# The residual kept token by feature in a two-block transformer kernel

## The chip, the cores and the metric

One core of one Trainium2 chip runs the whole kernel. The metric is device time in microseconds (us) of one execution; the figure before is the median of three runs, and one further execution was recorded by the hardware profiler. The trace gives every instruction's start and duration on the five engines, what it waited for, the DMA queues, and the clock that TensorE was granted.

## The reference

512 tokens of 1024 features pass through three blocks, all in float32.

- Layer 0: a gated convolution beside a chunked state-space mixer, projected out, then `x = layer_norm(ALPHA*x + mix)`, then a convolutional feed-forward (1024 to 2 x 2816, down to 1024), then `x = layer_norm(ALPHA*x + ffn)`.
- Layer 1: forgetting attention, projected out, the same layer norm, the same feed-forward, the same layer norm.
- A last block: `h = rmsnorm(x)`, differential attention and sparse attention on `h`, merged and projected out into `x = x + ...`, then `x = x + relu(rmsnorm(x) @ w_up)**2 @ w_down` with 4096 hidden features.

A layer norm needs, for each token, mean and variance over its 1024 features, and then a gain and an offset for each feature. A root-mean-square norm needs the mean square alone and has a gain only.

```
def layer_norm(x, g, b):
    mu = mean(x, -1); var = mean(square(x - mu), -1)
    return (x - mu) * rsqrt(var + LN_EPS) * g + b
```

## The kernel before

Activations are stored feature by token: a tile is 128 features (partitions) by 512 tokens, eight tiles make the residual X. Each float32 matrix product is made of three: activations and weights are split into a high part (rounded by ScalarE) and a low part (the difference, by VectorE), and high x high, low x high and high x low are accumulated in PSUM (mm3). Weights come as a stream of units of 512 KB. For each unit SP issues the DMA into one of two RAW buffers, ScalarE makes WH (hi, line 148), VectorE makes WL (lo, line 153), and TensorE runs 24 matmuls of 128x128 by 512 columns. hi of a unit waits until the unit two places before it in the stream has left TensorE (semaphore unit_done); TensorE waits for lo_ready; SP waits for lo_ready too before it refills RAW. ring_step names a unit by body and place and prepares the unit two places later.

A program order is written out by hand for each engine as a list of stages (plan). At the end of a stage each engine drains and raises stage_end, and mostly waits for all four; a stage marked AHEAD lets TensorE run on without waiting.

Down projections (out0b, down0, foxout, down1, out2, mdna) run in kmajor_pe: a unit holds two 128-row slices of the weight matrix and 512 of its 1024 output features, the weight block is the stationary operand, 512 tokens move, and the eight PSUM banks hold eight feature tiles. Bank 0 to 3 fill in the even units, 4 to 7 in the odd ones. mdnb alone already has tokens on the partitions (last_down_pe), as its sum is written to the output.

After out0b, down0, foxout and down1 comes a layer norm (ln_pe, ln_act, ln_dve, ln_pool). Features lie on partitions, so TensorE sums them with matmuls against a block of ones (fold_pe, line 553): VectorE adds residual and PSUM for eight tiles (line 624), TensorE sums, ScalarE evacuates, a second product spreads the mean (line 567), VectorE subtracts it (line 630), ScalarE squares (line 591), TensorE sums the squares, a product with single columns turns the variance so that tokens lie on partitions (line 575), ScalarE takes the root (line 595), VectorE the reciprocal (line 613), and a product with a diagonal spreads the factor (line 579). Then tile by tile: VectorE scales (line 638), GpSimd applies gain and offset into X (line 648), ScalarE makes the high part XH (line 608), VectorE the low part XL (line 643). The first unit pair of the next stage takes the tiles as they come. fill_pe (line 559) runs matmuls without use meanwhile. After down1 the same is done for an RMS norm behind the layer norm.

Each up-to-down step (up0 to down0, up1 to down1, mupa to mdna, mupb to mdnb) begins with a wait for the up projection's PSUM banks, and after the first two units TensorE waits for stage_end of the up stage. out2 has its norm's factor applied later: relu squared makes it a factor per token behind the last projection, so mupa starts from X times the gain; the squares are summed by TensorE between mupa's first units (square_sum_pe). In mupb VectorE adds mdna's eight banks, scaled per token, to X (add_banks), and TensorE turns the eight tiles of X for the output (residual_turn_pe, line 2945).

Of the kernel before, what the change touches and what calls it, by code (L numbers as in the profile page):

```python
# [27 lines left out]
P = 128  # L28
# [22 lines left out]
def build(nc, A, out):  # L51
# [65 lines left out]
    X = place("X", [P, KT, SEQ])  # L117
# [192 lines left out]

    def ring_step(fn, e, name, i, u):
# [34 lines left out]
    XT = a_("XT", 0, [P, NC_, DM])  # L346
    PROW = a_("PROW", 16, [P, 5, P])
    SWR = a_("SWR", 20, [P, KT, 80])
    su = sems("su", "xa xb r0 r1 par bc small ident tr evd eva hi xl sw zero")
# [97 lines left out]
    def setup_act(act):  # L447
# [21 lines left out]
    def setup_dve(dve):  # L469
        def out_of_psum(f):  # L470
            dve.wait_ge(su.tr, f + 1)
            dve.tensor_copy(X[:, f, :], PS[:, 2 + f % 6, :]).then_inc(su.evd, 1)

        def low(f):
            dve.wait_ge(su.hi, f + 1)
            if f % 2:
                dve.wait_ge(su.eva, f // 2 + 1)
            dve.tensor_tensor(XL[:, f, :], X[:, f, :], XH[:, f, :], ALU.subtract).then_inc(su.xl, 1)
        out_of_psum(0)
        out_of_psum(2)  # L480
# [58 lines left out]
    def normed(pe, s):

        return lambda k: pe.wait_ge(s.xl, s.at.xl + k + 1)

    FOLD = 1.0 / (64 * DM)

    def fold_pe(pe, bank, tile, ready, done, n=2):
        w = P // n
        for j in range(KT // n):  # L550
            ready(j)
            for hh in range(n):
                last = pe.matmul(PS[w * hh:w * hh + w, bank, :], ONES[:, 0:w], tile(n * j + hh), start=j == 0,
                                 stop=j == KT // n - 1)
            done(j, last)

    def fill_pe(pe, n):
        for _ in range(n):
            pe.matmul(PS[:, 5, :], WH[:, 0, 0:P], WH[:, 0, 512:1024], start=True, stop=True)

    def ln_pe(pe, s):
        def summed(j, last):
            if j == 1:
                last.then_inc(s.sum, 1)
        fold_pe(pe, 0, lambda m: X[:, m, :], lambda j: pe.wait_ge(s.res, s.at.res + 4 * j + 4), summed, 4)
        pe.wait_ge(s.ev, s.at.ev + 1)
        pe.matmul(PS[:, 1, :], ONES[:, :], LT[:, 2, :], start=True, stop=True).then_inc(s.mean, 1)
        ssq_pe(pe, s, 2)

    def ssq_pe(pe, s, nth=1, bufs=SQ):  # L570
        fold_pe(pe, 0, lambda m: LT[:, bufs[m % len(bufs)], :], lambda j: pe.wait_ge(s.sq, s.at.sq + 2 * j + 2),
                lambda j, last: last.then_inc(s.ssq, 1))
        pe.wait_ge(s.ev, s.at.ev + nth)
        for c in range(NC_):
            last = pe.matmul(PS[:, 6, c:c + 1], LT[:, 2, c * P:(c + 1) * P], ONES[:, 0:1], start=True, stop=True)
        last.then_inc(s.var, 1)
        fill_pe(pe, 5)
        pe.wait_ge(s.dg, s.at.dg + 1)
        pe.matmul(PS[:, 7, :], ONES[:, :], LT[:, 4, :], start=True, stop=True).then_inc(s.bc, 1)
        fill_pe(pe, 8)  # L580

    def evac_act(act, s, bank, nth, scale=FOLD):
        act.activation(LT[:, 2, :], PS[:, bank, :], ACT.Copy, scale=scale).then_inc(s.ev, 1)

    def square_act(act, s, ready, nth, eps, bufs=SQ):
        n = len(bufs)
        for m in range(KT):
            ready(m)
            if m >= n:
                act.wait_ge(s.ssq, s.at.ssq + (m - n) // 2 + 1)  # L590
            act.activation(LT[:, bufs[m % n], :], X[:, m, :], ACT.Square).then_inc(s.sq, 1)
        act.wait_ge(s.ssq, s.at.ssq + 4)
        evac_act(act, s, 0, nth)
        act.wait_ge(s.var, s.at.var + 1)
        act.activation(LT[:, 3, 0:NC_], PS[:, 6, 0:NC_], ACT.Sqrt, bias=EPS[:, eps:eps + 1]).then_inc(s.std, 1)

    def root_table_act(act):
        act.activation(LT[:, 3, 8:9], EPS[:, 0:1], ACT.Sqrt)

    def ln_act(act, s, g, b, split=True):  # L600
        root_table_act(act)
        act.wait_ge(s.sum, s.at.sum + 1)
        evac_act(act, s, 0, 1, 2 * FOLD)
        square_act(act, s, lambda m: act.wait_ge(s.cent, s.at.cent + m + 1), 2, 0)
        if split:
            for m in range(KT):
                act.wait_ge(s.tmp, s.at.tmp + m + 1)
                act.activation(XH[:, m, :], LT[:, SQ[m % 4], :], ACT.Identity, bias=PCOL[:, b + m:b + m + 1],
                               scale=PCOL[:, g + m:g + m + 1]).then_inc(s.hi, 1)

    def rstd_dve(dve, s):
        dve.wait_ge(s.std, s.at.std + 1)
        dve.reciprocal(LT[:, 3, 4:4 + NC_], LT[:, 3, 0:NC_])
        dve.drain()
        dve.tensor_tensor(LT[:, 4, :].rearrange("p (c t) -> p c t", c=NC_), IDF[:, :].unsqueeze(1).to_broadcast([P, NC_, P]),
                          LT[:, 3, 4:4 + NC_].unsqueeze(2).to_broadcast([P, NC_, P]), ALU.mult).then_inc(s.dg, 1)
# [2509 lines left out]
```

## Time and profile before

| | us |
|---|---|
| median of three runs | 2607.63 (2607.08 to 2611.69) |
| the profiled execution | 2612.01 |
| its span, first to last instruction | 2610.2 |
| TensorE matmuls, busy | 2515.4 (96%) |
| VectorE, busy | 1373.6 (53%) |
| ScalarE, busy | 982.5 (38%) |
| GpSimd, busy | 188.1 (7%) |

The mean granted clock of TensorE over the span is 0.987 of full speed. Matmuls are pipelined and their ends are modelled, so a start-to-start distance says more than a duration: two matmuls of 512 columns follow each other at 0.227 us, while each is shown as 0.39 us long. "Idle before, releaser" says how long the engine stood and whose signal ended it.

### The profile page before, as it was taken

What the parts mean: (1) busy time and instruction counts of PE and PEld (TensorE: products, weight loads), DVE (VectorE), ACT (ScalarE), POOL (GpSimd) and SP (SyncE); (2) the same over time, 40 slices, a digit from 0 to 9 for tenths busy, and PEclk for the clock granted to TensorE, in tenths of its full rate; (3) what the DMA queues carried; (4) which work ended last, traced back from release to release, by engine and by line L of the source; (5) the groups of instructions that cost most, each with busy time, mean ns of one, the idle gap of its engine ahead of it and who ended that gap; (6) DMA issues with size and microseconds to landing.
All of it is one profiled execution on the core that took longest, in us unless ns stands there. A gap on an engine that the chain in (4) does not pass through costs nothing. (4 is left out here: it accounts for less than half of the span.)

```text
span 2610.2 us, 34010 instructions
## 1 busy us (share of the span) xinstructions
PE 2515.4 (96%) x12200; PEld 1977.0 (76%) x12200; DVE 1373.6 (53%) x1975; ACT 982.5 (38%) x1727; POOL 188.1 (7%) x338
## 2 busy tenths in 40 slices
PE   8999999999999999999999899899998999999999
PEld 6877786888886876688888587678886558788787
DVE  6655436777424344577742567736555664542532
ACT  4333424333213244343321434624334652431331
POOL 0000001000001022100000100300101540000000
PEclk9999999999999999999999999999999999999999
DMA  4222222333222320233322132042222002333233
GB/s 130 81 71 73 81 89 70 97 96 96 91 97 57 96 65 17 65 97 96 96 97 96 44 98 89 1 136 73 81 73 65 1 1 89 89 96 95 83 91 103
DMA packets 277343, 206.62 MB, mean 79 GB/s; under 512 B 12100, under 2 KB 233969, under 8 KB 277233
## 3 DMA queue, kind: packets, MB, share of 16 engines
q1 hardware_dynamic: 270465, 198.64, 25.9%
q10 hardware_dynamic: 6768, 6.51, 0.7%
q8 instruction: 70, 1.15, 0.2%
q14 instruction: 40, 0.33, 0.0%
HBM read 203.02 MB, written 2.10 MB: 79 GB/s over the span
## 5 line engine op out<-in xcount | busy, mean ns | idle before, releaser
L153 DVE TENSOR_TENSOR WL<-RAW,WH 128x1024 fp32r<-128x1024 f32 x362 | 443.6, 1225 | 860.7 <-ACT WH L148 854.7
L148 ACT ACTIVATE WH<-RAW 128x1024 fp32r<-128x1024 f32 x362 | 383.1, 1058 | 1117.2 <-PE PS L162 858.2
L160 PE MATMUL PS<-XH,WH 128*128 128x512 f32 x1568 | 619.0, 395 | 11.7 <-DVE LT L2782 4.0
L162 PE MATMUL PS<-XH,WL 128*128 128x512 f32 x1568 | 612.1, 390 | 0.0
L161 PE MATMUL PS<-XL,WH 128*128 128x512 f32 x1568 | 611.9, 390 | 0.0
L160 PEld LDWEIGHTS PS<-XH,WH 128*128 128x128 f32 x1568 | 295.5, 188 | 78.6 <-issue 11.9
L162 PEld LDWEIGHTS PS<-XH,WL 128*128 128x128 f32 x1568 | 295.2, 188 | 62.4
L161 PEld LDWEIGHTS PS<-XL,WH 128*128 128x128 f32 x1568 | 295.5, 188 | 60.7 <-issue 1.0
L157 PE MATMUL PS<-WH,XH 128*128 128x512 f32 x416 | 165.9, 399 | 5.5 <-DVE CPOS L2550 2.7
L159 PE MATMUL PS<-WL,XH 128*128 128x512 f32 x416 | 163.9, 394 | 0.0
L158 PE MATMUL PS<-WH,XL 128*128 128x512 f32 x416 | 163.7, 393 | 0.0
L160 PE MATMUL PS<-FH,WH 128*128 (+1 forms) x352 | 137.2, 390 | 3.3 <-ACT UP L777 3.3
L162 PE MATMUL PS<-FH,WL 128*128 (+1 forms) x352 | 136.9, 389 | 0.0
L161 PE MATMUL PS<-FL,WH 128*128 (+1 forms) x352 | 136.9, 389 | 0.0
L648 POOL TENSOR_SCALAR X<-LT,PCOL 128x512 f32<-128x512 f32 x32 | 32.9, 1034 | 1216.9 <-DVE LT L638 1216.1
L1538 DVE TENSOR_REDUCE NM<-PS 128x2 f32<-128x1024 f32 (+3 forms) x128 | 101.6, 817 | 12.3 <-PE PS L1438 11.8
L157 PEld LDWEIGHTS PS<-WH,XH 128*128 128x128 f32 x416 | 79.3, 191 | 24.5 <-issue 4.5
L1588 POOL TENSOR_SCALAR PN<-PN,RW,GT 128x512 f32<-128x512 f32 (+3 forms) x128 | 76.2, 607 | 228.5 <-DVE RW L1548 228.3
L159 PEld LDWEIGHTS PS<-WL,XH 128*128 128x128 f32 x416 | 79.1, 190 | 16.9
L158 PEld LDWEIGHTS PS<-WH,XL 128*128 128x128 f32 x416 | 79.4, 191 | 16.1
L781 ACT ACTIVATE UT<-UT 128x512 f32<-128x512 f32 x44 | 27.8, 632 | 138.4 <-DVE UT L808 138.4
L160 PEld LDWEIGHTS PS<-FH,WH 128*128 128x128 f32 x352 | 66.1, 188 | 17.5 <-ACT UP L777 4.1
(503 smaller groups left out, 3685.4 us busy)
## 6 DMA issues: line engine op xcount, KB each, us to landing
RAW<-in_ffn_w_up SPq DMA_DIRECT2D x88, 512.0 KB, 3.7
RAW<-in_w_in SPq DMA_DIRECT2D x60, 512.0 KB, 3.5
RAW<-in_ffn_w_down SPq DMA_DIRECT2D x44, 512.0 KB, 3.5
RAW<-in_sc_ssm_w_in SPq DMA_DIRECT2D x42, 512.0 KB, 3.6
RAW<-in_w_mlp_up SPq DMA_DIRECT2D x32, 512.0 KB, 3.9
RAW<-in_w_mlp_down SPq DMA_DIRECT2D x32, 512.0 KB, 3.6
RAW<-in_fox_w_in SPq DMA_DIRECT2D x24, 512.0 KB, 3.6
RAW<-in_sc_ssm_w_out SPq DMA_DIRECT2D x16, 512.0 KB, 3.6
```

The costliest lines, as they stand in the source:

```text
L148: act.activation(WH[:, slot, :], RAW[:, slot, :], ACT.Copy).then_inc(hi_ready, 1)
L153: dve.tensor_tensor(WL[:, slot, :], RAW[:, slot, :], WH[:, slot, :], ALU.subtract).then_inc(lo_ready, 1)
L157: pe.matmul(o, ah, wh, start=first, stop=False)
L158: pe.matmul(o, al, wh, start=False, stop=False)
L159: return pe.matmul(o, ah, wl, start=False, stop=last)
L160: pe.matmul(o, wh, ah, start=first, stop=False)
L161: pe.matmul(o, wh, al, start=False, stop=False)
L162: return pe.matmul(o, wl, ah, start=False, stop=last)
L648: pool.tensor_scalar(X[:, m, :], LT[:, SQ[m % 4], :], PCOL[:, g + m:g + m + 1], PCOL[:, b + m:b + m + 1], ALU.mult, ALU.add).then_inc(s.px, 1)
L781: act.activation(UT[:, u, :], UT[:, u, :], ACT.Silu).then_inc(s.silu, 1)
L1538: last = dve.tensor_reduce(NM[:, col:col + 2], PS[:, 2 * (i % 2):2 * (i % 2) + 2, c0:c0 + n], AX, ALU.max, negate=True)
L1588: pool.tensor_scalar(p, p, RW[:, col:col + 1], 1.0 if gate is None else gate(t, hh, qb), ALU.mult, ALU.mult)
```

## The change

- X is now 4 chunks of 128 tokens (partitions) by 1024 features. It is loaded so from the input; setup makes XH and XL straight from the PSUM turn.
- All down projections, and out0a, use the activations as the stationary operand and 512 weight columns as the moving one (rows_pe). The number of matmuls and their size stay. rows_pe is written out straight; kmajor_pe kept most of down0, down1 and mdna in a hardware loop. The last four units are reordered (rows_unit): both units that finish the first 512 features come before both that finish the second. In the last pair the work goes by chunk, so that the PSUM banks of the second half are done one after the other. The first unit uses the four banks that the stage before did not use (lead), so its start has no wait for them; the second unit waits for stage_end.
- A layer norm per chunk: VectorE adds residual and PSUM half by half and takes bn_stats of each half; bn_aggr gives mean and variance, ScalarE the root, VectorE reciprocal and shift, ScalarE applies both to the chunk (VectorE does half of the last chunk).
- TensorE then turns X into feature tiles (turn_tile: four transposes for a tile), four tiles before the next stage's first matmul and four between its first matmuls (tiles_pe). VectorE applies gain and offset out of PSUM (TT), ScalarE makes XH, VectorE XL.
- The residual itself gets its gain and offset on GpSimd in the stage that follows (residual_pool), with the rows of gain and offset spread over partitions by two DMAs, issued by ScalarE at the start of each down stage.
- The two weight-low parts of the next stage's first two units are made by GpSimd (last_low_pool) after out0b, down0, foxout and out2.
- After down1: gain and offset on X by GpSimd for two chunks, by VectorE for two; squares with a running sum on ScalarE, root, reciprocal, a scaled copy HT, which is turned.
- out2 adds rows, turns them tile by tile, and squares are summed on ScalarE beside mupa's units. mdna's sums are added to X as rows on VectorE, the first half before mupb begins; mupb and mdnb have no turning and no add of their own left.

```diff
-    X = place("X", [P, KT, SEQ])
+    X = place("X", [P, NC_, DM])
+    def rows_unit(name, p):
+        n = size[name][1]
+        q = p - 2 * (n - 2)
+        return (p // 2, p % 2) if q < 0 else (n - 2 + q % 2, q // 2)
+    def first_tiles_pe(pe, s, lead, fills):
+        pe.wait_ge(s.z, s.at.z + 1)
+        fill_pe(pe, (lead + 3) % 8, fills[0])
+        pe.wait_ge(s.z, s.at.z + NC_ - 1)
+        pe.wait_ge(s.stat, s.at.stat + NC_)
+        for f in range(4):
+            turn_tile(pe, s, X, f, range(NC_ - 1))
+        pe.wait_ge(s.z, s.at.z + NC_ + 1)
+        for f in range(4):
+            turn_tile(pe, s, X, f, (NC_ - 1,))
+        fill_pe(pe, 2, fills[1])
+    def second_halves_dve(dve, s, lead, wait):
+        for c in range(NC_ + 1):
+            if c < NC_:
+                add_half(dve, lead, 1, c, wait)
+            if c:
+                dve.wait_ge(s.root, s.at.root + c)
+                dve.reciprocal(RSTD[:, c - 1:c], SDEV[:, c - 1:c])
+            dve.drain()
+            if c:
+                dve.tensor_scalar(SHIFT[:, c - 1:c], MEAN[:, c - 1, 0:1], RSTD[:, c - 1:c], -1.0, ALU.mult,
+                                  ALU.mult).then_inc(s.rst, 1)
+            if c < NC_:
+                half_stats(dve, 1, c)
+                dve.drain()
+                dve.bn_aggr(MEAN[:, c, :], STAT[:, 12 * c:12 * c + 12]).then_inc(s.stat, 1)
+    def chunks_act(act, s, name, cols):
+        for c in range(NC_):
+            root_act(act, s, c)
+            if c == 2:
+                split_at(hi, act, name, 1)
+            unit_var_act(act, s, c, cols if c == NC_ - 1 else DM)
+            if c == 1:
+                split_at(hi, act, name, 2)
+    def residual_pool(pool, s, GB, n):
+        pool.wait_ge(s.turned, s.at.turned + KT)
+        pool.wait_ge(gb, 32 * n)
+        for c in range(NC_):
+            pool.tensor_tensor(X[:, c, :], X[:, c, :], GB[:, 0, :], ALU.mult)
+            pool.drain()
+            pool.tensor_tensor(X[:, c, :], X[:, c, :], GB[:, 1, :], ALU.add)
+        pool.drain()
+    def rows_pe(pe, name, ah, al, lead, behind=False, tail=None, fresh=True, arrives=None):
...
+        def begin(p):
+            i, u = rows_unit(name, p)
+            pe.wait_ge(lo_ready, first[name] + p + 1)
+            if behind and i == 0 and u == 1:
+                pe.wait_ge(stage_end, 4 * passed["pe"])
...
+        for cs in ((0, 1), (2,), (3,)):
+            for q in (p + 1, p + 2):
...
+    def last_low_pool(pool, name):
+        pool.wait_ge(lo_ready, first[name] + 2 * size[name][1])
+        for back in (2, 1):
+            split_at(lo, pool, name, back)
```

After down1 (down1_norms), TensorE and ScalarE:

```diff
+            pe.wait_ge(n.z, n.at.z + 1)
+            fill_pe(pe, 7, 35)
+            for c in range(NC_):
+                pe.wait_ge(r.z, r.at.z + c + 1)
+                for f in range(4):
+                    turn_tile(pe, r, HT, f, (c,))
+                if c == 2:
+                    fill_pe(pe, 2, 6)
+            fill_pe(pe, 2, 5)
...
+                act.activation(JUNK[:, :], X[:, c, :], ACT.Square, accum_out=SQSUM[:, c:c + 1])
+                act.drain()
+                act.activation(ROOT[:, c:c + 1], SQSUM[:, c:c + 1], ACT.Sqrt, bias=EPS[:, 1:2],
+                               scale=1.0 / DM).then_inc(r.root, 1)
+                if c:
+                    scaled_act(act, c - 1)
```

## Rows read from the trace of the kernel before

**Rows 1.** Stretches: window, length, busy by engine (count): PE, PEld, DVE, ACT, POOL; clock, DMA.
```profile
409.60:429.60 20.00, 14.47 (x59) 5.42 (x57) 11.94 (x20) 9.55 (x16) 2.06 (x3) 0.91 0.12 36
790.50:811.50 21.00, 15.56 (x60) 5.76 (x59) 12.00 (x20) 10.95 (x17) 2.12 (x3) 0.84 0.13 36
1070.30:1090.30 20.00, 14.33 (x59) 5.29 (x58) 11.97 (x20) 10.95 (x17) 2.09 (x3) 0.91 0.12 35
1451.20:1486.60 35.40, 25.34 (x98) 10.77 (x96) 17.62 (x30) 16.57 (x27) 6.01 (x8) 0.90 0.06 20
2332.50:2419.50 87.00, 86.98 (x383) 71.99 (x384) 20.43 (x18) 16.55 (x16) 0.00 (x0) 1.00 0.31 94
2419.50:2430.00 10.50, 6.46 (x22) 4.89 (x21) 8.39 (x13) 1.06 (x1) 0.00 (x0) 0.84 0.25 73
2518.40:2605.40 87.00, 86.99 (x384) 72.02 (x384) 23.53 (x24) 15.49 (x15) 0.00 (x0) 1.00 0.28 85
```

**Rows 2.** Timeline, TensorE, first matmul of up0: start, duration, idle before, releaser.
```profile
429.65 0.50 PE L160 MATMUL PS<-XH,WH 128*128 128x512 f32 x1 [1.18 <-DVE XL L643]
```

**Rows 3.** Timeline, TensorE from up0 to down0.
```profile
668.94 0.39 PE L162 MATMUL PS<-XH,WL 128*128 128x512 f32 x1
670.96 0.50 PE L160 MATMUL PS<-FH,WH 128*128 128x512 f32 x1 [1.63 <-ACT UP L777]
```

**Rows 4.** Stretch behind out2, line 160 alone: length, PE busy (count), PEld, clock, DMA.
```profile
2238.70:2265.30 26.60, 12.90 (x32) 6.01 (x33) 1.00 0.31 89
```

**Rows 5.** Timeline, TensorE, one of mupb's eight turns.
```profile
2441.74 0.40 PE L162 MATMUL PS<-XH,WL 128*128 128x512 f32 x1
2441.97 0.60 PE L2945 MATMUL PS<-IDF,X 128*128 128x128 f32 x4
2442.33 0.48 PE L160 MATMUL PS<-XH,WH 128*128 128x512 f32 x1
```

**Rows 6.** Groups, VectorE: tiles, shapes, count, busy us, mean ns of one.
```profile
L153 DVE TENSOR_TENSOR WL<-RAW,WH 128x1024 fp32r<-128x1024 f32 x362 | 443.6, 1225 | 860.7 <-ACT WH L148 854.7 <-issue 1.9
L1538 DVE TENSOR_REDUCE NM<-PS 128x2 f32<-128x512 f32 x32 | 21.7, 677 | 0.6 <-PE PS L1438 0.6
L624 DVE SCALAR_TENSOR_TENSOR X<-X,PS 128x512 f32<-128x512 f32 x32 | 19.5, 680 | 0.0
L671 DVE SCALAR_TENSOR_TENSOR XL<-LT,PCOL,XH 128x512 fp32r<-128x512 f32 x8 | 5.8, 750 | 0.6
L613 DVE RECIPROCAL LT<-LT 128x4 f32<-128x4 f32 x5 | 0.9, 178 | 27.4 <-ACT LT L595 27.4
```

**Rows 7.** Groups, ScalarE, in the same form.
```profile
L148 ACT ACTIVATE WH<-RAW 128x1024 fp32r<-128x1024 f32 x362 | 383.1, 1058 | 1117.2 <-PE PS L162 858.2 <-PE PS L159 253.7 <-DVEq L338 4.7
L608 ACT ACTIVATE XH<-LT,PCOL 128x512 fp32r<-128x512 f32 x24 | 18.9, 813 | 15.2 <-DVE LT L638 15.2
L2807 ACT ACT_TABLE_LOAD x2 | 2.6, 1283 | 0.0
L595 ACT ACTIVATE LT<-PS,EPS 128x4 f32<-128x4 f32 x5 | 1.3, 264 | 5.7 <-PE PS L575 5.7
```

**Rows 8.** Groups, GpSimd, in the same form.
```profile
L1752 POOL TENSOR_TENSOR RABN<-TABN,BCP 128x64 f32<-128x64 f32 x4 | 1.3, 322 | 9.0 <-DMA TABN<-in_rope_tok 9.0
L1754 POOL TENSOR_TENSOR RABQ<-TABD,BCP 128x32 f32<-128x32 f32 x4 | 2.0, 512 | 0.0
L1754 POOL TENSOR_TENSOR RABK<-TABD,BCP 128x32 f32<-128x32 f32 x4 | 1.0, 256 | 0.0
```

**Rows 9.** Timeline, GpSimd in the first and the last layer norm.
```profile
427.54 9.22 POOL L648 TENSOR_SCALAR X<-LT,PCOL 128x512 f32<-128x512 f32 x8 [401.76 <-DVE LT L638]
...
1468.94 6.01 POOL L648 TENSOR_SCALAR X<-LT,PCOL 128x512 f32<-128x512 f32 x8 [371.52 <-DVE LT L638]
```

**Rows 10.** Timeline behind up0: VectorE's last instruction, ScalarE's first of down0.
```profile
676.31 0.69 DVE L814 TENSOR_TENSOR FL<-FY,FH 128x512 f32 x1 [0.94 <-ACT FH L783]
...
677.51 1.06 ACT L148 ACTIVATE WH<-RAW 128x1024 fp32r<-128x1024 f32 x1 [1.37 <-DVEq L338]
```

More of the change, by code:

```diff
@@ L309, in build @@
     final = STREAM[-1][0]
+    ROWS = ("out0b", "down0", "foxout", "down1", "out2", "mdna", "mdnb")
+    def rows_unit(name, p):
+        n = size[name][1]
+        q = p - 2 * (n - 2)
+        return (p // 2, p % 2) if q < 0 else (n - 2 + q % 2, q // 2)
     def ring_step(fn, e, name, i, u):
@@ L582, in evac_act @@
[L582 to L595, printed above, removed]
@@ L597, in root_table_act @@
-    def root_table_act(act):
[L598 to L609, printed above, removed]
@@ new lines, in bank_of, with turn_tile, fill_pe @@
+    def bank_of(lead, u, c):
+        return (lead + 4 * u + c) % 8
+    def turn_tile(pe, s, src, f, chunks, free=None):
+        for c in chunks:
+            last = pe.transpose(PS[:, 4 + f % 4, c * P:(c + 1) * P], src[:, c, f * P:(f + 1) * P], IDF[:, :])
+        if NC_ - 1 in chunks:
+            last.then_inc(s.turned, 1)
+    def fill_pe(pe, bank, n):
+        for _ in range(n):
+            pe.matmul(PS[:, bank, :], IDB[:, :], IDB[:, :].unsqueeze(1).to_broadcast([P, NC_, P]), start=True, stop=True)
@@ L2787, in build @@
-    n0, n1, n2, n3 = (norm_turn(xl=n) for n in (KT, KT, KT, 0))
+    n0, n1, n2 = (norm_turn() for _ in range(3))
+    n3 = plain_turn()
     f0, f1 = ffn_turn(), ffn_turn()
     ua, ub = (turn(up_s, relu=2 + 16, y=2 + 16, hi=16) for _ in range(2))
-    fin = sems("fin", "half tr ev tail out st")
-    OT = a_("OT", 72, [P, NC_, DM])
-    r0 = rms_turn(0)
-    rl = turn(norm_s, cent=KT, sq=KT, ssq=1, ev=1, var=1, dg=1, bc=1, tmp=1, px=KT, hi=KT, xl=KT)
-    def with_norm(name, ah, al, n, g, b, behind=None, fresh=True, nxt=None):
+    fin = sems("fin", "added sum tail out st")
@@ L2797, in with_norm @@
+    r0 = rms_turn()
+    rl = turn(norm_s, z=NC_, turned=KT, hi=KT, xl=KT)
+    def with_norm(name, ah, al, n, lead, gains, g, b, behind=False, fresh=True, nxt=None):
         tail = tail_of(name)
+        wait = bank_done(tail)
         def f_pe(pe):
-            kmajor_pe(pe, name, ah, al, behind, tail, fresh)
-            ln_pe(pe, n)
+            rows_pe(pe, name, ah, al, lead, behind, tail, fresh)
+            first_tiles_pe(pe, n, lead, (10, 7))
         def f_act(act):
-            split_only(hi, act, name)
@@ L2845, in out2_norm @@
         tail = tail_of(name)
-        ready = bank_ready(tail)
+        wait = bank_done(tail)
         g = C_ML2
@@ L3025, in build @@
         out2_norm(),
-        mlp_up("mupa", ua, after=(rl.xl, rl.at.xl), behind=(square_sum_pe, square_sum_act, square_sum_dve)) + (AHEAD,),
-        (lambda e: kmajor_pe(e, "mdna", MH, ML, (ua.relu, ua.at.relu + 2 + 16)), lambda e: split_only(hi, e, "mdna"),
-         lambda e: split_only(lo, e, "mdna"), None),
-        mlp_up("mupb", ub, add=fin.half, turn_pe=residual_turn_pe, turned_act=residual_act) + (AHEAD,),
-        (last_down_pe, lambda e: split_only(hi, e, "mdnb"), last_down_dve, None),
+        mlp_up("mupa", ua, 0, after=lambda pe: tiles_pe(pe, rl, X), beside=(square_sum_act, square_sum_dve)) + (AHEAD,),
+        (lambda e: rows_pe(e, "mdna", MH, ML, 4, True), lambda e: split_only(hi, e, "mdna"), mdna_dve, None, AHEAD),
+        mlp_up("mupb", ub, 4, free=(fin.added, NC_), added=mdna_rest_dve) + (AHEAD,),
+        (lambda e: rows_pe(e, "mdnb", MH, ML, 0, True, last_tail), lambda e: split_only(hi, e, "mdnb"), last_down_dve, None),
     ]
+    last_tail = tail_of("mdnb")
     STAGES = {k: [p[j] for p in plan] for j, k in enumerate(("pe", "act", "dve", "pool"))}
```

631 lines of the change are left out of this document (298 added, 333 removed).

## The prediction

> **What bounds the kernel now.** I first read the windows. In mdna TensorE is busy 86.98 of 87.0 us, 384 matmuls of 512 columns, one every 0.2266 us, at full clock; mdnb, the form with tokens on the partitions, has the same 87.0 us for 384 [rows 1]. Inside such stages nothing but the number of matmuls counts, and the change keeps it. What it can move lies between stages. Four windows of [rows 1] run from a norm's last useful matmul to the next one: 20.0, 21.0, 20.0 and 35.4 us. Less the 0.23 that any successor takes, 19.8, 20.8, 19.8 and 35.2 us are lost, 95.6 in all. Then I read the timeline for who ends them: the low part XL releases TensorE in the end [rows 2], after a chain in which TensorE, ScalarE, VectorE and GpSimd take turns. Third, the smaller gaps: four up-to-down steps like that at 669 [rows 3], mdna to mupb (window at 2419.5 of [rows 1]), the sums of squares in mupa [rows 4] and eight turns in mupb [rows 5].
>
> Times below count from the start of the last matmul of a down projection. All durations come from the profiled execution, 2612.0 us (2610.2 of span, 1.8 around it); the median is 4.4 lower, and the gain is taken off that as it stands.
>
> **Layer norms after out0b, down0, foxout.** The ordering leaves the last four PSUM banks done at -6.4, -5.05, -2.33 and +0.39 (six matmuls of 0.227 each per chunk and unit). Per chunk VectorE adds (0.68), makes reciprocal and shift of the chunk before (0.18 each), takes statistics of 512 columns and joins them (0.18) [rows 6]. bn_stats isn't in this trace: at least a small operation (0.18), at most a low part of 1024 columns (1.23); I take the reduction over 512 columns, 0.68, nearest in kind. So 1.9 us a chunk, and VectorE keeps up: chunk 1 has its shift at -1.3. ScalarE normalizes 1024 columns: between 1.06 (high part, no scale and bias) and 1.63 (twice 512 columns with both) [rows 7], I take 1.25, so chunk 1 is done at 0.0. From there ScalarE's order decides: high part of a weight 1.06, root 0.26, high part 1.06, chunk 2 1.25, root 0.26: 3.9; VectorE's two small operations: 4.25; half of chunk 3, 0.81: 5.1. With hand-overs 5.2. One transpose 0.3 [rows 5]: 5.5; gain and offset from PSUM 0.68: 6.2; XH 0.81: 7.0; XL 0.75: TensorE starts at 7.8. Ahead of an up projection ScalarE also loads a table (1.28 and a small operation) before XH: 8.2.
>
> TensorE's first 16 transposes fit into the wait. The other 16 lie between useful matmuls: a turn of four costs 2442.33 - 2441.74 - 0.227 = 0.36 [rows 5], four of them 1.45. A tile's low part comes every 1.4 us, a tile feeds six matmuls (1.36) plus its share of turns, so TensorE isn't starved. Loss after: 7.8 - 0.23 + 1.45 = 9.0 for down0, 9.4 for the others. Gain 10.4 + 11.8 + 10.4 = **32.6**. With the ends for bn_stats and the normalizing, a norm gains 0.3 more to 1 less.
>
> GpSimd has two low parts of 1024 columns, high parts ready at 1.06 and 2.38. Its two-input operation took 0.256 for 32 elements and 0.322 for 64, 0.0021 us an element, or 0.512 for 32 elsewhere [rows 8]: 2.3 us, at most twice that, 4.6; at least 1.2, VectorE's time. At 2.3 they end at 3.4 and 5.7, needed at 7.8 and 8.5: free. A longer cover is not there, see the second rival. Its port is the doubt: eight operations took 6.0 us beside VectorE work with one operand in PSUM, and 9.2 where every second VectorE operation, XL, read two SBUF tiles [rows 9]. The Trainium skill (GPSIMD Engine Reference, section 8, key points) says the same, that GpSimd shares its SBUF interfaces with VectorE and contends with two-input instructions; the trace agrees, 1.15 against 0.75 us each. Its section 3 prices a two-input add of 2048 float32 at 4.5 us and keeps elementwise work on VectorE; 1024 would be 2.25, an estimate by that page, and by it the sum stays as it is.
>
> GpSimd's gain and offset on X (8 x 2.3 us, up to 37) lie under the next stage of over 70 us. The two 512 KB loads of gains share the DMA engines with the weights, busy 0.31 [rows 1]: free.
>
> **down1.** GpSimd ends chunk 0 at -2.4 + 4.8 = 2.4 and chunk 1 at 7.2. VectorE, whose signal for chunk 2 waits for that, ends chunk 3 at 9.7 (2 x 1.23), a weight low part at 11.0, two reciprocals at 11.2. ScalarE stands there with the scaled copy of chunk 0. Then six passes of 1.1 to 1.3 and two roots, copy 0, square 2, copy 1, square 3, copies 2 and 3: 18.8. Six idle-filling matmuls stand between the turns of chunks 2 and 3, 1.3 us at full clock, 2.6 at half; I take the middle: 20.3 for the first tile, then XH and XL: 21.9 (21.2 to 22.5). Minus 0.23, plus 1.45 for turns. Tiles 5 to 7 are turned as late as 10 us after that start, so VectorE leaves the stage 11.5 after it, and a weight's high and low part (2.3) then miss the 12.4 us of the two prepared units by 1.4. Loss 24.5, gain **10.7**; with GpSimd between 1.2 and 4.6, 11.4 to 1.4.
>
> **out2 to mupa.** Before: 26.6 us hold 97 matmuls, 22.0, so 4.6 lost [rows 4]. The sums on TensorE go; four squares go to ScalarE beside units (2.5 us a unit, 2.3 already there, 5.44 available: hidden, and if not, one unit waits under 1 us). New: last add 1.1, turn 1.5, XH 2.3, XL 3.05, then tiles every 0.75 against 0.68 and four turns between: unit 0 ends 4.6 late. Gain **0**.
>
> **Up to down.** Each of the four loses 2.02 - 0.23 = 1.8 [rows 3]. The first unit now starts at once; the second waits for stage_end. Behind mupa and mupb the others finish high part, relu, square, high and low (some 4 us by [rows 6, 7]) within that unit's 5.44: gain 2 x 1.8 = **3.6**. Behind up0 the chain is longer: VectorE ended at 677.0 and the barrier let ScalarE go at 677.51 [rows 10], while the first unit would end at 669.17 + 5.44 = 674.6. The second stalls 2.9: 1.1 worse, twice, **-2.2**. Ahead of its next high part ScalarE now issues two DMAs and loads the root table, about 2.5 us; the unit made then is needed 5.4 after the barrier, 0.5 to spare.
>
> **mdna, mupb, end.** The window at 2419.5 holds 22 matmuls (5.0 us) in 10.5 [rows 1]: 5.5 lost, part of it at half clock. Now four adds (2.7) must end before mupb; they begin when the weight part after unit 14 is made, -2.7, so 0.3 is left: **+5.2**. Eight turns of 0.36 go: **+2.9**. The end (last add, last store) and setup stay: 0.
>
> Sum: 32.6 + 10.7 + 0 + 3.6 - 2.2 + 5.2 + 2.9 = 52.8. Profiled execution 2559, median 2607.6 - 53 = **2555**.
>
> **Rivals.** (1) GpSimd late: 4.6 us an operation. down1 gains 9.3 less (two operations in a row for each of two chunks); the second low part ends at 10.3 where 8.5 is needed, 4.8 over three norms; out2's first 1.7. Together 16: 2571. For it: 0.512 against 0.256 for one shape [rows 8] and the contention of [rows 9], and the page's rule above, which would keep these on VectorE. Against: most rows sit at the lower price.
>
> (2) The clock falls in the new gaps and the first matmuls pay. In the window at 2419.5 a gap of 4.4 us was followed by a granted clock of 0.84 over 10.5 us [rows 1], that is (1 - 0.84) x 10.5 = 1.7 us lost at the lower of its two levels (1.2 of 2.4 GHz). Seven gaps (four norms, two up-to-down, out2) so paid: 12 us, 2567. For it: each norm window holds such a dip (0.84 to 0.91). Against: there it fell on the norm's own matmuls, and the fills stand close to the restart.
>
> (3) Slower: TensorE's program written out straight. down0, down1 and mdna, 60 units, leave their hardware loop. If straight code starves TensorE, each unit pays; from 0.9 us a unit (53 / 60) the gain is gone, at 1.1 the time is 2620. Against: mdnb is straight code at 0.2266 [rows 1].
>
> (4) No change: weights can't come faster. Against: the queues ran at 94 GB/s with DMA engines busy 0.31 [rows 1].
>
> **Chances.** The forecast 0.66 (2548 to 2563, from the ends of bn_stats, normalizing and fills), rival 1 0.14, rival 2 0.14, rival 3 0.04, rival 4 0.02. The range 2543 to 2574 takes in the first two rivals. 0.2% (5 us) is about what a measurement can tell from no change: faster 0.94, same 0.02, slower 0.04.
>
> **What would show it.** From the last row matmul to the next: 8 us after three norms and 22 after down1, instead of 20 and 35; the waits there end by XL. Turns of four every third of a microsecond between the first matmuls. A stall of 2.9 behind the first unit of down0 and down1, none at mdna and mdnb. GpSimd's low parts at 2.3 us. The prediction is wrong if the norm gaps stay above 12 us, if GpSimd releases TensorE, if matmuls in rows_pe stand wider than 0.227, or if granted clock under 1 lies on the first units of stages.

## The result, and the profile after

The changed kernel took 2598.85 us (median of five runs, 2597.31 to 2599.76), the kernel before 2611.69 beside it (five runs, 2607.08 to 2612.81). The ratio is 0.9954, with a 95% interval of 0.9943 to 0.9965. The forecast was 2555 with a range from 2543 to 2574, so the sign was right and three quarters of the gain are missing. The profiled execution took 2598.46 us, against 2612.01 of before.

The page of the kernel after, span and TensorE's row:

```profile
span 2596.6 us, 33572 instructions
PE 2495.5 (96%) x12131; PEld 1978.8 (76%) x12131; DVE 1404.7 (54%) x1984; ACT 971.0 (37%) x1707; POOL 247.5 (10%) x342
```

The span is 13.6 us shorter. VectorE is busier by 31 us and GpSimd by 59 than the table of before says; for GpSimd new work is the reason, for VectorE mostly not, as will be seen.

Stretches of the kernel after, in the columns of [rows 1]. The first three run from a norm's last useful matmul to the next (after out0b, down0, down1); the fourth is the step from mdna to mupb; the last is the beginning of up0:

```profile
409.81:418.61 8.80, 6.25 (x35) 3.26 (x34) 6.62 (x12) 6.99 (x11) 4.68 (x2) 1.00 0.37 111
798.96:807.74 8.78, 6.26 (x35) 3.26 (x34) 6.58 (x12) 5.51 (x9) 4.66 (x2) 1.00 0.39 109
1457.82:1483.67 25.85, 16.00 (x65) 7.92 (x63) 14.44 (x20) 16.53 (x27) 7.99 (x4) 0.74 0.14 42
2418.00:2428.50 10.50, 10.24 (x46) 8.27 (x45) 6.14 (x8) 3.24 (x4) 0.00 (x0) 1.00 0.27 78
418.61:460.25 41.64, 30.09 (x127) 23.95 (x128) 36.36 (x34) 11.09 (x18) 20.81 (x8) 0.88 0.14 41
```

The gaps of 20.0 and 21.0 in [rows 1] are 8.8 now (the one after foxout, 8.78 as well), and 35.4 became 25.85. The stretch at mdna's end had 22 matmuls in 10.5 us before and has 46 now, at a clock of 1.00. So three norms and the end of mdna went nearly as forecast; the norm behind down1 fell short by 4 us. The fifth line shows where the gain went: in the first 41.64 us of up0 only 127 matmuls start. At one every 0.2266 us there would be 184 at least (the turns among them are shorter); some 57, or 13 us, are missing, in a stretch into which the change had put GpSimd's eight instructions.

One stretch has to be set aside first. Between 1700 and 2004 us lie attention stages whose code the change leaves as it was, and yet they took 3 us less. Stretches of the kernel before, then of the kernel after, from the first of that part's matmuls to the last:

```profile
1699.97:2004.09 304.12, 295.37 (x1507) 244.24 (x1508) 163.38 (x275) 112.32 (x162) 13.77 (x40) 0.98 0.31 90
1702.38:2003.55 301.17, 292.32 (x1507) 242.11 (x1508) 163.21 (x275) 112.32 (x162) 13.73 (x40) 0.99 0.32 91
```

The matmuls are as many; the granted clock differs. In the nine profiled executions with the new form (this kernel and the eight experiments) the stretch takes from 299.0 to 304.3 us, so 3 of the 13.6 us are no work of the change, and a difference of 3 us between two executions says little unless the trace shows where it lies.

What each term of the sum became, from the starts of TensorE's matmuls in both traces (negative is a gain):

| term | forecast | measured | how |
|---|---|---|---|
| three norms, with the turns behind them | -32.6 | -29.1 | gaps -11.2, -12.2, -11.2; the stages behind +1.8 each, by up0 without its stalls, 241.1 (first experiment) against 239.3 |
| up0 and up1, GpSimd beside VectorE | 0 | +30.9 | 255.8 and 257.3 against 241.1 |
| down1 | -10.7 | -4.4 | gap -9.6, the stage behind +5.2 (137.7 to 142.9), a stall of 2.1 among it |
| up0 and up1 to down | +2.2 | +4.2 | steps -1.53 each, down0 +4.45, down1 +2.84 |
| mupa to mdna, mupb to mdnb | -3.6 | -3.0 | 2.02 to 0.50 and 0.49 |
| mdna to mupb, and mupb's turns | -8.1 | -9.3 | step 4.43 to 0.65, mupb 92.45 to 86.93 |
| out2 to mupa; the end; the stretch at 1700; the rest | 0 | -2.9 | +0.4; -1.2; -2.9; +0.8 |
| sum | -52.8 | -13.6 | span -13.6 |

### What stalls up0

Timeline of the kernel after, GpSimd at the beginning of up0 (gain and offset on X, lines 665 and 667):

```profile
429.32 2.40 POOL L665 TENSOR_TENSOR X<-X,GBA 128x1024 f32<-128x1024 f32 x1 [13.67 <-DVEq L346]
431.87 2.71 POOL L667 TENSOR_TENSOR X<-X,GBA 128x1024 f32<-128x1024 f32 x1
434.53 2.59 POOL L665 TENSOR_TENSOR X<-X,GBA 128x1024 f32<-128x1024 f32 x1
...
448.10 2.61 POOL L667 TENSOR_TENSOR X<-X,GBA 128x1024 f32<-128x1024 f32 x1
```

The same timeline, VectorE, ScalarE and TensorE (the convolution's taps are lines 838, 840 and 843, a weight's low part line 201):

```profile
431.63 0.69 DVE L201 TENSOR_TENSOR WL<-RAW,WH 128x512 fp32r<-128x512 f32 x1 [2.21 <-ACT WH L192]
432.24 2.62 DVE L838 TENSOR_SCALAR UT<-UP,PCOL 128x512 f32<-128x512 f32 x1
434.96 2.71 DVE L840 SCALAR_TENSOR_TENSOR UT<-UP,PCOL,UT 128x512 f32<-128x512 f32 x1
437.76 2.71 DVE L843 SCALAR_TENSOR_TENSOR UT<-UP,PCOL,UT 128x512 f32<-128x512 f32 x1
440.39 2.82 DVE L201 TENSOR_TENSOR WL<-RAW,WH 128x512 fp32r<-128x512 f32 x1
...
451.29 0.63 ACT L816 ACTIVATE UT<-UT 128x512 f32<-128x512 f32 x1 [18.19 <-DVE UT L843]
...
443.26 0.51 PE L160 MATMUL PS<-XH,WH 128*128 128x512 f32 x1 [3.50 <-DVE WL L201]
...
455.56 0.80 PE L160 MATMUL PS<-XH,WH 128*128 128x512 f32 x1 [8.05 <-DVE WL L153]
```

Read the ends. GpSimd's second instruction ends at 434.58, VectorE's tap at 434.86; the third ends at 437.12, the next tap at 437.67. From 432 to 451 VectorE ends one instruction for each of GpSimd's, whatever its own length. A tap takes 0.54 or 0.75 us alone, a low part of 512 columns 0.69 (its first row here). Seven held instructions took 18.8 instead of 4.8, so VectorE loses 14.1 us; TensorE, which waits for low parts, stands twice (the two last rows: 3.9 and 8.7 us from start to start), and loses 14.7 in up0 and 16.2 in up1. ScalarE stood 18 us for the last tap.

The Trainium skill says this outright (SBUF — State Buffer, Who interferes with whom): the port pair that GpSimd shares with VectorE goes to whichever of them issues first, for the length of a whole instruction, and the other stands. On VectorE's side it is needed by an instruction with two inputs in SBUF, where GpSimd's reads SBUF too, and by a single-input one in a mode with two ports, which `tensor_scalar` can enter. The trace agrees: 0.75 became 2.71, and the single-input tap of 0.54 (a `tensor_scalar`) became 2.62; which mode that tap ran in no trace here shows.

Beside the same kind of GpSimd work, in the norm after out0b, VectorE's statistics over SBUF took 0.68 (0.69 elsewhere), which is their time alone, as were the additions from PSUM beside GpSimd in down1 (0.69), but half of the last chunk was held. Timeline of the kernel after, GpSimd, ScalarE and VectorE there:

```profile
410.97 4.68 POOL L153 TENSOR_TENSOR WL<-RAW,WH 128x1024 fp32r<-128x1024 f32 x2 [386.25 <-ACT WH L148]
...
413.76 0.81 ACT L626 ACTIVATE X<-X,STAT 128x512 f32<-128x512 f32 x1 [0.52 <-DVE STAT L613]
...
411.38 0.68 DVE L592 BATCH_NORM_STATS2 STAT<-X 128x6 f32<-128x512 f32 x1
...
413.82 2.11 DVE L2841 TENSOR_SCALAR X<-X,STAT 128x512 f32<-128x512 f32 x1
```

VectorE's half ends at 415.93, ScalarE's at 414.57: the same operation on the same number of columns, and only VectorE's stands until GpSimd's second low part is through (415.65).

### down1 and the second unit

Timeline of the kernel after, down1's norm, GpSimd, then VectorE, then ScalarE:

```profile
1460.63 2.35 POOL L2922 TENSOR_TENSOR X<-X,GBB 128x1024 f32<-128x1024 f32 x1 [0.18 <-issue]
1463.13 3.14 POOL L2924 TENSOR_TENSOR X<-X,GBB 128x1024 f32<-128x1024 f32 x1
...
1461.67 2.40 DVE L2903 TENSOR_TENSOR X<-X,GBB 128x1024 f32<-128x1024 f32 x1
1464.14 3.21 DVE L2905 TENSOR_TENSOR X<-X,GBB 128x1024 f32<-128x1024 f32 x1
1467.55 1.23 DVE L2903 TENSOR_TENSOR X<-X,GBB 128x1024 f32<-128x1024 f32 x1 [0.20 <-DVEq L2908]
...
1471.53 1.15 ACT L2890 ACTIVATE HT<-X,STAT 128x1024 f32<-128x1024 f32 x1 [3.67 <-DVE STAT L2894]
```

The third VectorE row is the length alone, 1.23. The first two are held, and ScalarE then waits 3.67 us for a reciprocal that stands behind all of it in VectorE's order.

Timeline of the kernel after, TensorE, the step from up0 to down0 (the answer to [rows 3]) and the one behind down0's first unit:

```profile
674.42 0.39 PE L162 MATMUL PS<-XH,WL 128*128 128x512 f32 x1
674.91 0.49 PE L157 MATMUL PS<-WH,FH 128*128 128x512 f32 x1
...
680.27 0.39 PE L159 MATMUL PS<-WL,FH 128*128 128x512 f32 x1
682.86 0.47 PE L157 MATMUL PS<-WH,FH 128*128 128x512 f32 x1 [2.20 <-DVEq L346]
```

The first unit starts at once, and the second comes 2.59 late, released by the stage's end. From 684 to 687 matmuls follow each other at 0.427, the spacing of the lower clock level.

### The profile page after: what moved, and what is told of

It is laid out like the page before. It is cut to its first block and busy times, and to the rows that moved or that the text cites. A ratio compares the mean times of both kernels' runs of the same rounds, so it can differ in the third digit from the quotient of the medians.

```text
span 2596.6 us, 33572 instructions
## 1 busy us (share of the span) xinstructions
PE 2495.5 (96%) x12131; PEld 1978.8 (76%) x12131; DVE 1404.7 (54%) x1984; ACT 971.0 (37%) x1707; POOL 247.5 (10%) x342
## 5 line engine op out<-in xcount | busy, mean ns | idle before, releaser
L157 PE MATMUL PS<-WH,FH 128*128 128x512 f32 x352 | 138.3, 393 | 4.7 <-DVEq L346 4.4
L158 PE MATMUL PS<-WH,FL 128*128 128x512 f32 x352 | 137.9, 392 | 0.0
L159 PE MATMUL PS<-WL,FH 128*128 128x512 f32 x352 | 137.7, 391 | 0.0
L153 POOL TENSOR_TENSOR WL<-RAW,WH 128x1024 fp32r<-128x1024 f32 x8 | 18.7, 2359 | 884.8 <-ACT WH L148 884.8
L157 PE MATMUL PS<-WH,MH 128*128 128x512 f32 x256 | 99.9, 390 | 0.2
L159 PE MATMUL PS<-WL,MH 128*128 128x512 f32 x256 | 99.7, 390 | 0.0
L158 PE MATMUL PS<-WH,ML 128*128 128x512 f32 x256 | 99.7, 389 | 0.0
```

The lines of the kernel that those rows point to most:

```text
L153: dve.tensor_tensor(WL[:, slot, :], RAW[:, slot, :], WH[:, slot, :], ALU.subtract).then_inc(lo_ready, 1)
L157: pe.matmul(o, ah, wh, start=first, stop=False)
L158: pe.matmul(o, al, wh, start=False, stop=False)
L159: return pe.matmul(o, ah, wl, start=False, stop=last)
```

## The experiments

Theory A: a VectorE instruction of the kinds held above ends only with the GpSimd instruction beside it, and that is what up0 and up1 lost. The rivals are named by letter in the expectations: a late start (B), a cost that doesn't go by the single instruction (C), and a hold by any GpSimd instruction, whatever its number of inputs (D). The kernel before took 2612.4 us beside the first four runs and 2612.3 beside the last four, so the times can be set side by side.

**e1_no_gain: GpSimd's gain and offset left out.**

```
-  lambda e: residual_pool(e, n0, GBA, 1), AHEAD),      # up0, and n2, 3 in up1
+  lambda e: e.wait_ge(gb, 32), AHEAD),                 # gb, 96 in up1
```

> The changed kernel without GpSimd's gain and offset on the residual in up0 and up1 (16 instructions; the residual keeps its normalized value there, so the output is another). In the changed kernel TensorE stood 3.9 and 8.7 us behind the first unit pair of up0 and 3.9 and 8.5 in up1, while each of eight VectorE instructions took 2.6 to 2.8 us beside a GpSimd instruction of as much. Theory A (a two-input GpSimd instruction holds the way into SBUF that VectorE's instructions with two SBUF reads, or tensor_scalar from SBUF, need too): those eight fall back to 0.5 to 0.8 us, the four stalls go, and with them the half-clock matmuls behind; the kernel is 28 to 34 us faster than the changed one. Theory B (late start: VectorE leaves the norm later than before, and the queue behind it would be late in any case): stalls of more than 8 us per stage stay, gain under 5 us.

Measured: 2569.42 us in one run, 29.4 below the changed kernel. Stretch of this kernel (it begins with up0's first matmul, as the one of 41.64 us above), then two of VectorE's groups between 428 and 452 us:

```profile
418.35:459.99 41.64, 41.64 (x191) 34.58 (x192) 31.46 (x45) 16.74 (x27) 0.00 (x0) 1.00 0.27 78
```

```profile
L840 DVE SCALAR_TENSOR_TENSOR UT<-UP,PCOL,UT 128x512 f32<-128x512 f32 x5 | 3.8, 752 | 0.5 <-issue 0.2
L838 DVE TENSOR_SCALAR UT<-UP,PCOL 128x512 f32<-128x512 f32 x5 | 2.7, 541 | 0.0
```

191 matmuls instead of 127 in the same time, no stall, the clock back at 1.00, the taps at 0.75 and 0.54. VectorE's first low part in up0 starts no earlier against TensorE's first matmul than before (13.06 us behind it, where the changed kernel had 13.02), and no stall is left, so B falls. up0 takes 241.1 us; that gives the 14.7 and 16.2 of the table.

**e2_gain_in_down: the same instructions, one stage later.** GpSimd runs gain and offset in down0 and down1, where VectorE has only a low part per unit; VectorE's first addition waits for them.

```
 def first_halves_dve(dve, name, lead, wait):
+    if name in ("down0", "down1"):
+        dve.wait_ge(gained, ("down0", "down1").index(name) * 2 + 1)
 ...
+    def f_pool(pool):                  # with_norm; down1_norms has the same with n2
+        if name == "down0":
+            residual_pool(pool, n0, GBA)
+        last_low_pool(pool, name)
```

> Gain and offset of the residual of up0 and up1 moved to GpSimd's part of the down projection behind (down0, down1), where VectorE has one instruction of 1.23 us in 5.44; the first add there waits for it. Theory A: up0 and up1 lose their stalls (some 12 us each and the slow matmuls behind), in down0 and down1 about eight weight low parts take 2 to 3.5 us instead of 1.23, which the 4.3 us between a high part and its use cover; 28 to 33 us faster than the changed kernel, some 2567 us. Theory B: under 5 us faster. If the low parts were late instead, down0 and down1 would each grow by several us.

Measured: 2568.44 us (four runs), ratio to the kernel before 0.9832 with an interval of 0.9816 to 0.9849. Timeline of this kernel in down0, GpSimd, then VectorE:

```profile
667.20 2.38 POOL L669 TENSOR_TENSOR X<-X,GBA 128x1024 f32<-128x1024 f32 x1 [252.49 <-DVEq L346]
669.73 2.38 POOL L671 TENSOR_TENSOR X<-X,GBA 128x1024 f32<-128x1024 f32 x1
672.07 3.39 POOL L669 TENSOR_TENSOR X<-X,GBA 128x1024 f32<-128x1024 f32 x1
...
670.49 2.70 DVE L153 TENSOR_TENSOR WL<-RAW,WH 128x1024 fp32r<-128x1024 f32 x1 [3.61 <-ACT WH L148]
675.73 3.36 DVE L153 TENSOR_TENSOR WL<-RAW,WH 128x1024 fp32r<-128x1024 f32 x1 [2.53 <-ACT WH L148]
```

VectorE is held here too, 2.70 and 3.36 instead of 1.23, and holds GpSimd in turn (3.39); of the four low parts beside GpSimd's eight instructions these are the two longest, the others took 1.26 and 1.51. With one such instruction per unit of 5.44 us nothing is late but 0.5 us in down1 (a start-to-start step of 0.72 instead of 0.23 at 1316.90). The instructions themselves are cheap; what counts is how many VectorE instructions on the way to TensorE stand beside them.

**e3_quarters: each GpSimd instruction cut into four of 256 columns.**

```
+ for q in range(4):                       # and the same for the addition
+     w = slice(q * DM // 4, (q + 1) * DM // 4)
+     pool.tensor_tensor(X[:, c, w], X[:, c, w], GB[:, 0, w], ALU.mult)
- pool.tensor_tensor(X[:, c, :], X[:, c, :], GB[:, 0, :], ALU.mult)
```

> The changed kernel with each of the 16 GpSimd instructions of up0 and up1 cut into four of 256 columns; the same work in four times the instructions. Theory A (held per instruction): a VectorE instruction waits for at most one piece of about 0.7 us, so it takes 1.0 to 1.5 instead of 2.7; the stalls of 3.9 and 8.7 shrink to under 1 and under 3, gain 18 to 30 us. Theory C (the two engines share a rate as long as both are busy, whatever the pieces): VectorE's instructions stay at 2.4 to 2.8 and the gain is under 5 us.

Measured: 2582.2 us in one run, 16.6 below the changed kernel, just under A's range. Timeline of this kernel in up0, GpSimd, VectorE, TensorE:

```profile
435.51 4.16 POOL L667 TENSOR_TENSOR X<-X,GBA 128x256 f32<-128x256 f32 x4
...
432.57 1.05 DVE L845 SCALAR_TENSOR_TENSOR UT<-UP,PCOL,UT 128x512 f32<-128x512 f32 x1
...
444.02 0.50 PE L160 MATMUL PS<-XH,WH 128*128 128x512 f32 x1 [2.63 <-DVE WL L153]
```

The tap takes 1.05 instead of 2.71, so the hold goes by the single instruction, and C falls. The lower end of A's range was too high because the pieces wait too: four take 4.16 where one took 2.40, so VectorE is held less, but for longer, and TensorE still stalls (2.63 in the last row, where A had under 1).

**e4_one_input: the same number of columns with one input.** The eight instructions become a multiply and add with two column scalars, so the residual's values are others.

```
- pool.tensor_tensor(X[:, c, :], X[:, c, :], GB[:, 0, :], ALU.mult)   # and the addition
+ pool.tensor_scalar(X[:, c, :], X[:, c, :], PCOL[:, C_LMG:C_LMG + 1], PCOL[:, C_LMB:C_LMB + 1], ALU.mult, ALU.add)
```

> The changed kernel with the 16 two-input GpSimd instructions of up0 and up1 replaced by as many with one input of the same 1024 columns and two column scalars (so the residual gets other values). By the 0.7 to 0.8 us for 512 columns they take about 1.2 us. Theory A (two inputs matter): VectorE's instructions stay near 0.5 to 0.9 us, as in the norms of the kernel before beside one-input GpSimd work; stalls go, gain 26 to 34 us. Theory D (any GpSimd instruction holds the way until its end): VectorE's instructions take 1.2 to 1.4 us each while it lasts, GpSimd is done in about 11 us instead of 21; the stalls shrink to a third or less, gain 20 to 28 us.

Measured: 2575.89 us in one run, 23.0 below the changed kernel. Timeline of this kernel in up0, GpSimd, then VectorE:

```profile
430.22 1.20 POOL L667 TENSOR_SCALAR X<-X,PCOL 128x1024 f32<-128x1024 f32 x1 [0.17 <-issue]
431.40 1.92 POOL L665 TENSOR_SCALAR X<-X,PCOL 128x1024 f32<-128x1024 f32 x1
...
431.88 0.53 DVE L838 TENSOR_SCALAR UT<-UP,PCOL 128x512 f32<-128x512 f32 x1
432.51 1.35 DVE L840 SCALAR_TENSOR_TENSOR UT<-UP,PCOL,UT 128x512 f32<-128x512 f32 x1
```

GpSimd's instruction is half as long, 1.20, and so is the hold: 1.35 to 1.55 for a tap. Two inputs on GpSimd's side are not needed for it; that part of A's wording falls, and D stands for the two kinds of GpSimd instruction run here, both with their input in SBUF. Who comes first matters: the tap at 431.88 kept its 0.53, and GpSimd's instruction of 431.40 became 1.92.

With this settled, three kernels on top of e2 took up the other terms that had missed.

**e5_chunk3_scalar: ScalarE makes all of the last chunk.**

```
- chunks_act(act, n, name, 512)
+ chunks_act(act, n, name, DM)
- dve.tensor_scalar(X[:, c, 512:DM], ..., ALU.mult, ALU.add).then_inc(n.z, 1)
```

> As e2_gain_in_down, but ScalarE makes all 1024 columns of the last chunk z in the three norms, and VectorE's half of it goes. Theory A (a VectorE instruction on SBUF ends only with the GpSimd instruction beside it): in e2 VectorE's half of the last chunk takes 2.10 us at 412.89 beside GpSimd's two low parts (410.03 to 414.71), where ScalarE's half takes 0.81; with 1024 columns ScalarE takes 1.24, so the last chunk is ready 0.9 us earlier and each of the three norms 0.6 to 0.9 shorter (ScalarE's table load, 0.43 later, takes some of it back where a Silu table follows): 2566.3, that is 1.6 to 2.7 below e2's 2568.4. Rival R (TensorE's restart hangs on ScalarE's chain: chunk, table load 1.28, first high part, and not on the last chunk's z): ScalarE's chain ends 0.4 later, so 0 to 1.3 slower than e2: 2568.4 to 2569.7.

Measured: 2566.64 us (2564.82 to 2568.5, four runs), 1.8 below e2, which alone is hardly more than the runs differ. The trace is clearer; stretch of this kernel from out0b's last matmul to up0's first:

```profile
408.47:416.48 8.01, 6.26 (x35) 3.27 (x34) 4.53 (x11) 7.26 (x11) 4.67 (x2) 1.00 0.31 92
```

8.01 instead of 8.80 (the other two 7.87 and 8.01 instead of 8.76 and 8.78): 0.8 each, as A had it, although ScalarE does more. R's slower side is refuted.

**e6_down1_order: down1's norm in another order.** GpSimd takes one chunk, VectorE three, and each reciprocal stands behind the next chunk's gain.

```
- ON_POOL = 2
+ ON_POOL = 1
          dve.drain().then_inc(r.y, 1)
+         factor_dve(dve, c - 1)
- for back in (2, 1):
-     split_at(lo, dve, name, back)
-     for c in ((0, 1), (2, 3))[2 - back]: factor_dve(dve, c)
+ split_at(lo, dve, name, 2); factor_dve(dve, NC_ - 1); split_at(lo, dve, name, 1)
```

> As e2_gain_in_down, but in down1's norm GpSimd takes only the first chunk's gain and offset, VectorE the other three, and VectorE makes the reciprocal of chunk c-1 right behind the gain of chunk c, ahead of the two low weight parts. Theory A (held beside GpSimd, and a reciprocal that stands behind long work): VectorE's gain pairs take 2.5 us each once GpSimd is done instead of 5.7 for the first, all three end at 1438.2 instead of the 1438.94 of two chunks, ScalarE's 3.67 us wait for the first reciprocal goes, the last scaled chunk ends at 1442.7 instead of 1447.5: 4 to 6 us below e2, about 2563.7 (GpSimd alone 2.4 an instruction, VectorE's first pair 2.4 + 1.3 beside the end of GpSimd's). Rival R (VectorE is full there and the work only changes hands): 0 to 1 us, 2567.4 to 2568.4.

Measured: 2562.86 us (four runs), 5.6 below e2. Timeline of this kernel, VectorE, then ScalarE:

```profile
1429.87 1.22 DVE L2912 TENSOR_TENSOR X<-X,GBB 128x1024 f32<-128x1024 f32 x1
...
1432.66 0.16 DVE L2903 RECIPROCAL STAT<-STAT 128x1 f32<-128x1 f32 x1 [0.28 <-ACT STAT L2887]
...
1433.95 1.13 ACT L2899 ACTIVATE HT<-X,STAT 128x1024 f32<-128x1024 f32 x1
```

Nothing is held, since GpSimd ends at 1428.6, and ScalarE makes the first scaled copy without waiting. From down1's last matmul to the next is 21.07 us instead of e2's 25.15. The forecast had 21.9 for this point, from an order in which it had put no hold.

**e7_second_unit: the second unit waits for its banks alone.** The stage's end is awaited one unit later, and ScalarE's first high part goes ahead of the loads and the table.

```
+ if copied is not None and p == 1:
+     pe.wait_ge(copied.copied, copied.at.copied + 4 + 2 * FT)
- if behind and i == 0 and u == 1:
+ if behind and p == (1 if copied is None else 2):
      pe.wait_ge(stage_end, 4 * passed["pe"])
```

> As e2_gain_in_down, but the second unit of down0 and down1 waits only for ScalarE's copies out of the banks that it takes (the stage's end is awaited at the third unit), ScalarE makes its first high part of the stage ahead of the gains' loads and the Sqrt table, and GpSimd starts its gains behind the first low part. Theory B (TensorE idles 2.6 us behind the first unit for the bank wait alone, then runs some 7 matmuls at the half clock): the gaps of 2.61 and 2.62 go, with the half-clock matmuls behind the one in down0 (1.5) and the 0.72 at 1316.90: 5 to 7 us below e2, about 2562.4. Rival R (the stage's end sets the first high part, 1.06, and the low part, 1.23, so the third unit waits in the second's place): high and low part end at 669.6 and the second unit, started at 664.9, ends at 670.3, so at most 1 us of it would come back; R in full, with the gap only moved, is 2567 to 2568.4.

Measured: 2562.42 us (four runs), 6.0 below e2. Stretch of this kernel, down0 from its first matmul to its last, 528 in all:

```profile
660.09:780.01 119.92, 119.87 (x527) 98.93 (x528) 42.16 (x48) 28.38 (x31) 22.24 (x8) 1.00 0.35 105
```

119.92 instead of 124.03 in e2, and down1 119.94 instead of 123.06; both gaps and the half-clock matmuls are gone, and the third unit does not wait in the second's place. So the wait for the whole stage's end, where the copies out of the banks are enough, was the cause of the gap, and R falls. ScalarE's order and GpSimd's later start went in with it; which of them kept the third unit on time no run separates.

**e8_all: the three together**, with the third low part from the end made ahead of VectorE's last first-half addition.

```
+ if c == NC_ - 1: split_at(lo, dve, name, 3)
  add_half(dve, lead, 0, c, wait)
- if c == NC_ - 1: split_at(lo, dve, name, 3)
```

> e5, e6 and e7 together on e2, and VectorE makes the weights' third low part from the end ahead of the last chunk's first addition. If the parts add: 2.1 + 4.7 + 6.0 + 0.5 to 1.5 for the order of the low part = 13.3 to 14.3 below e2's 2568.4, so 2554 to 2556, ratio to the kernel before 0.978. Rival R (the parts hide one another, as the clock falls in whichever gap is left): 2558 to 2562.

Measured: 2550.38 us (2547.17 to 2554.08, five runs), ratio to the kernel before 0.9771 with an interval of 0.9755 to 0.9787. The page of this kernel:

```profile
span 2548.3 us, 33561 instructions
PE 2479.3 (97%) x12131; PEld 1968.5 (77%) x12131; DVE 1375.0 (54%) x1983; ACT 972.3 (38%) x1707; POOL 244.8 (10%) x340
```

That is 18.1 below e2, 4.7 more than the parts add up to. The traces of the two show where it lies. The reordered low part is worth 1.6 us: out0b and foxout are 0.6 and 0.4 shorter than in e2, down0 and down1 0.3 each shorter than in e7 (119.62 now). Most of the rest is the untouched stretch of attention stages, 299.0 here and 304.1 in e2's profiled execution. This version beats both kernels: it keeps the change and has 48.5 us less than the changed kernel. VectorE is 30 us less busy than there with GpSimd as busy as before, so most of those 30 us were standing and not work.

## Why the prediction was wrong

**The step that failed** is the sentence on GpSimd's gain and offset: 8 x 2.3 us "lie under the next stage of over 70 us", and nothing more. The duration was right (2.40 where nothing was beside it), and GpSimd was never late, so rival 1 did not happen. But cover was asked for on one engine only. The two rows of [rows 9] show what VectorE does to GpSimd, and the text stopped there; what GpSimd does to VectorE it put at nothing. That side stands in the same trace, in the norm after out0b, where GpSimd's instruction ran from 428.29 to 429.06. Timeline of the kernel before, VectorE:

```profile
428.46 1.14 DVE L643 TENSOR_TENSOR XL<-X,XH 128x512 fp32r<-128x512 f32 x1
430.12 0.68 DVE L643 TENSOR_TENSOR XL<-X,XH 128x512 fp32r<-128x512 f32 x1
```

The first ends 0.54 behind GpSimd's end and takes 1.14; the second began before GpSimd's next instruction (430.29) and kept its 0.68. It is one short hold, beside an instruction of 0.77. With 2.3 us in its place the price could have been estimated: a unit of 5.44 us needs a low part and three taps of VectorE, and four instructions held for 2.4 us each are 9.6. This term is 30.9 of the 39 us that are missing. Of the signs of being wrong that the prediction names, one appeared, a granted clock under 1 on the first units of a stage (0.88 in up0), as a consequence of the stalls. GpSimd itself released TensorE in none of the changed stages; it acted through VectorE.

**The norms** came out 3.5 short. Their gap is 8.8 where 8.2 and 7.8 were forecast, and e5 shows why: the half chunk on VectorE was held, 2.11 us, where the sum had 0.81. The turns behind, 1.45 in the sum, cost 1.8. Statistics of 512 columns took 0.69 and their joining 0.21 where 0.68 and 0.18 were taken; the low parts on GpSimd took 4.68 for two, as forecast.

**down1** missed by 6.3, 3.95 in the gap and 2.4 behind it. In the gap, the same term was left out. Of the step "GpSimd ends chunk 0 at 2.4 and chunk 1 at 7.2" the first half held, 2.6 behind the last matmul; the second came at 8.5, as GpSimd's last addition took 3.14 beside VectorE's. And the sum gave VectorE's first gain and offset no hold (2.40 and 3.21 instead of 1.23 each), which put chunk 3 at 12.3 instead of 9.7, and everything behind it 2.6 later; the lower clock in the gap (0.74 granted on the average of 25.85 us, and six fills in 2.77 us, where the middle of 1.3 and 2.6 was taken) did the rest. Behind the gap, the stall was forecast at 1.4 and came at 2.35 less 0.23, the turns took some 1.8 as elsewhere instead of 1.45, and for 3 us behind the stall (from 1499.8) matmuls followed each other at 0.427, which the sum did not have.

**The second unit** behind up0 and up1 was forecast with 2.9 and came 2.59 and 2.60 behind the first. Not counted was the clock: in down0 matmuls at 0.427 followed for 3 us, in down1 none. This is rival 2 in two places, here and behind down1. At the three norms it did not happen, as their gaps show 1.00 and up0 restarts at 0.23 a matmul; later in up0 the clock is down (0.88), but behind a stall with another cause.

**Right** were mdna to mupb and its turns (9.3 against 8.1; of the step 0.65 is left, 0.42 over the usual distance, where 0.3 was forecast), mupa to mdna and mupb to mdnb (3.0 against 3.6), and out2 to mupa (0.4 against 0). Rivals 3 and 4 fall: the row form written out runs at 119.62 for 528 matmuls in e8, 0.2270 each, and no wait of TensorE in the changed stages ended with a DMA.

## What to carry to other kernels

Work that is put on GpSimd under another stage is not free because GpSimd is idle: list what VectorE runs beside it, and count one GpSimd instruction's length for each VectorE instruction that reads two SBUF tiles, or that scales one with column scalars from SBUF to SBUF. Put it under a stage in which VectorE has few of these per unit, or where one operand comes from PSUM, and leave it out of the chain that ends a gap. When two engines are seen to slow each other in a trace, price both directions.

## What the runs showed of the hardware that was not expected

- A VectorE instruction of 0.54 us with one SBUF input and column scalars was held to 2.62 beside a GpSimd instruction of 2.40, as long as one with two inputs. An instruction over one SBUF input that makes statistics (0.68), and additions with one operand in PSUM (0.69), were not.
- The two take turns by whole instructions and do not divide a rate: VectorE's length follows GpSimd's (2.71, 1.35 and 1.05 us beside instructions of 2.40, 1.20 and some 0.7 us), and GpSimd's grows by what VectorE runs between (2.40 to 3.39 beside a low part of 1.23).
- A stall can cost more than itself: behind the 3.88 us in up0, the 2.59 in down0 and the 2.35 behind down1, TensorE ran the first matmuls at 0.23 us and several more at 0.427, the lower of its two levels, instead of 0.227. Behind the 2.60 in down1 it did not.
